# Stationary weight pieces all written 64 bytes into their slot of the split ring

## The chip, the core and the metric

The kernel runs on one core of a Trainium2 chip. The metric is device time in microseconds, the median of several executions of the whole program. Beside the timed runs there is one profiled execution, from which every duration below is read.

## The reference, cut to what matters

Two transformer blocks run one after the other on 256 tokens of width 2048, in float32. Nearly all the work is a chain of products of activations and weights:

```
h = rmsnorm(x, pre_mix_g);  proj = h @ w_in            # q_a k_a v_a q_b k_b v_b f_b, two attentions
x = x + rmsnorm(concat(o_a, o_b) @ w_out, post_mix_g)
h = rmsnorm(x, pre_ffn_g);  u = causal_dwconv(h @ w_up) # 2048 -> 2 x 5632
x = x + rmsnorm((gelu(gate) * val) @ w_down, post_ffn_g)
...
h = rmsnorm(x, norm_mix); proj = h @ w_in_2             # stick-breaking attention, GLA, SGU
x = x + (mix * silu(gate)) @ w_out_2
x = x + cross_attention(x, mem)                         # w_xq, w_xkv, w_xo
return rmsnorm(x, final_norm)
```

## The kernel before, in words

**Three products for one.** Each float32 operand is split into a high part in the type fp32r and a remainder, also fp32r. `three` (lines 1485 to 1489) issues three matmuls for each product: high by high (L1487), high by low (L1488), low by high (L1489). Each matmul instruction brings its own load of the stationary operand (LDWEIGHTS, engine PEld in the profile).

**The ring.** Weights stream from memory in pieces of 128 x 1024 floats (512 KB), in the order of the table `PLAN`. A piece goes through one of four slots: the sync engine loads it into `raw`, ScalarE copies it to `w_hi` as fp32r (L464), VectorE writes the remainder to `w_lo` (L891), and TensorE multiplies. ScalarE may write a slot of `w_hi` when TensorE is done with the piece that was there four pieces earlier (`mm_done`), and the sync engine may refill `raw` when `lo_ready` has counted. A slot of `w_hi` and `w_lo` has 1024 + `ROOM` floats, and `PIECE_AT` says how many floats from the slot's head piece u begins. `place(u, ...)` hands that number to the split on ScalarE, to the split on VectorE and to TensorE's `group`.

**Two kinds of groups.** In a group of mode "T" the weights are stationary (128 x 128) and the activations, kept transposed in `hT_hi` and `hT_lo`, move, 256 columns a matmul: kv_a, q_a, q_b, k_b, w_up, gla_qk, sb_q, sb_k, xk and xq, 35 groups of 8 pieces and 192 matmuls each, and kv_a with 4 pieces and 96. In a group of mode "tok" the activations are stationary and the weights move, 512 columns a matmul. In both, the loops of a group run over its pieces, the two 128-row chunks of a piece, and the four (T) or two (tok) output tiles. A T piece is 24 matmuls, a tok piece 12.

**Where the pieces lie before.** tok pieces start at the slot's head (0 floats). kv_a starts there too, read with `wide(w_hi, j, 4, 256)` at L1564. The other T groups have offsets of their own in `AT`: q_a 4 and 8 floats, q_b 12 and 20, k_b 16 and 28, w_up 24 (all 22 groups), gla_qk 32, sb_q 36 and 40, sb_k 48 and 56, xk 64, xq 60. The small loop behind `PIECE_AT` makes an exception: the first three pieces of w_up, w_down and xq are written ahead by code of the group before, and take that group's offset (0 for w_up and xq; w_up's 24 for the first three of w_down).

**Order around it.** The program is written out by hand, engine by engine. Attention heads (`head`), the GLA levels and the stick-breaking steps are put between the pieces of the projection groups as side work. Behind the last group, xo, come 24 matmuls that read `w_hi` as moving operand from 32 and from 64 floats into a slot (L1869), and six calls of `three` with the stationary operand at 2 floats (L1871). Nothing reads what they write. The final scaling and the four stores of the output (L373) do not wait for them.

**Addresses.** Tensors are laid out in the order of the `keep` and `region` calls. With `ROOM` of 128 a slot is 4608 bytes, nine times 512. From the head of `w_hi` to `hT_hi` there are 44544 bytes, 87 times 512 (the tensors between add up to that with their rounding to 32 bytes). So an offset of 0 floats means that the stationary weights and the moving activations start at the same place modulo 512 bytes, 16 floats that the weights stand 64 bytes further on, 64 floats 256 bytes. `spacer` is a filler that sets this.

Of the kernel before, what the change touches and what calls it, by code (L numbers as in the profile page):

```python
# [24 lines left out]
P = 128  # L25
S = 256
# [27 lines left out]
W = 512  # L54
# [12 lines left out]
GROUP = {}  # L67
for _g, (_name, _n) in enumerate(PLAN):
# [3 lines left out]

ROOM = 128
AT = {GROUP["w_up"][0] + e: 24 for e in range(22)}
AT.update({GROUP["q_a"][0]: 4, GROUP["q_a"][1]: 8, GROUP["q_b"][0]: 12, GROUP["k_b"][0]: 16, GROUP["q_b"][1]: 20,
           GROUP["k_b"][1]: 28, GROUP["gla_qk"][0]: 32, GROUP["sb_q"][0]: 36, GROUP["sb_q"][1]: 40,
           GROUP["sb_k"][0]: 48, GROUP["sb_k"][1]: 56, GROUP["xk"][0]: 64, GROUP["xq"][0]: 60})
PIECE_AT = [AT.get(g, 0) for g, (_, n) in enumerate(PLAN) for _ in range(n)]  # L80
for _name, _before in (("w_up", "w_out"), ("w_down", "w_up"), ("xq", "w_out2")):
    for _j in range(SLOTS - 1):
        PIECE_AT[FIRST_PIECE[GROUP[_name][0]] + _j] = AT.get(GROUP[_before][0], 0)


def place(u, i=None, step=0):

    return PIECE_AT[u + (0 if i is None else i * step if isinstance(i, int) else step)]
# [17 lines left out]
def build(nc, A, out):  # L106
    with ExitStack() as ctx:
# [3 lines left out]
        def region(specs):  # L111

            with ExitStack() as scope:
                return [scope.enter_context(nc.sbuf_tensor(n, shape, dt)) for n, shape, dt in specs]

        def keep(name, shape, dt=F32):
            return ctx.enter_context(nc.sbuf_tensor(name, shape, dt))

        x_tok = keep("x_tok", [P, NB, D])
        raw = keep("raw", [P, SLOTS, PIECE])  # L120
        w_hi = keep("w_hi", [P, SLOTS, PIECE + ROOM], F32R)
        w_lo = keep("w_lo", [P, SLOTS, PIECE + ROOM], F32R)
        ident = keep("ident", [P, P])
# [3 lines left out]
        (conv,) = region([("conv", [P, 4, 2 * FFT], F32)])  # L127
        (gate_up,) = region([("gate_up", [17, S], F32)])
        keep("conv_place", [P, 4, 2 * FFT])
        fr_raw = keep("fr_raw", [P, KC, 16])  # L130
        fr_hi = keep("fr_hi", [P, KC, 16], F32R)
        fr_lo = keep("fr_lo", [P, KC, 16], F32R)
# [2 lines left out]
        idle = ones[:, :].bitcast(BF16)  # L135
        part_sq = keep("part_sq", [P, NB, 8])

        keep("spacer", [P, 24])


        hT_hi, hT_lo = region([("hT_hi", [P, KC, S], F32R), ("hT_lo", [P, KC, S], F32R)])
# [81 lines left out]
        bank = [ctx.enter_context(nc.psum_tensor(f"bank{i}", [P, 512], F32)) for i in range(4)]  # L223
# [54 lines left out]
        def wide(t, s, kcs, w, at=0):  # L278
            return t[:, s, at:at + kcs * w].rearrange("p (k n) -> p k n", k=kcs)
# [1204 lines left out]
        def _(pe):  # L1484
            def three(o, l_hi, l_lo, r_hi, r_lo, start, stop):

                pe.matmul(o, l_hi, r_hi, start=start, stop=False, skip_group_check=True)  # L1487
                pe.matmul(o, l_hi, r_lo, start=False, stop=False, skip_group_check=True)  # L1488
                return pe.matmul(o, l_lo, r_hi, start=False, stop=stop, skip_group_check=True)  # L1489
# [71 lines left out]

            for j in range(4):
                pe.wait_ge(lo_ready, j + 1)
                hi, lo = wide(w_hi, j, 4, 256), wide(w_lo, j, 4, 256)  # L1564
                for c in range(4):
                    k = 4 * j + c
                    pe.wait_ge(loT_done, max(k + 1, 4))
                    for m in range(2):
                        ins = three(bank[m][:, 0:S], hi[:, c, m * P:(m + 1) * P], lo[:, c, m * P:(m + 1) * P],
                                    hT_hi[:, k, :], hT_lo[:, k, :], k == 0, k == KC - 1)  # L1570
                ins.then_inc(mm_done, 1)
# [292 lines left out]
                group(GROUP["xo"][e], "tok", kcs=(2, 2), heads=e == 0)  # L1864


            for at in (32, 64):
                for n in range(12):
                    pe.matmul(bank[4][:, :], hT_hi[:, n, 0:P], w_hi[:, n % 2, at:at + W], start=True, stop=True)  # L1869
            for n in range(6):  # L1870
                three(bank[4][:, 0:S], w_hi[:, n % 2, 2:2 + P], w_lo[:, n % 2, 2:2 + P], hT_hi[:, n, :], hT_lo[:, n, :], True, True)  # L1871


_INS = ['x', 'pre_mix_g', 'w_in', 'b_forget', 'sinks', 'grp_swa_g', 'grp_fox_g', 'w_out', 'post_mix_g', 'pre_ffn_g',
        'w_up', 'conv_w', 'conv_b', 'w_down', 'post_ffn_g', 'mem_2', 'norm_mix_2', 'w_in_2', 'w_gla_gate_up_2',
        'b_gla_gate_2', 'sgu_norm_2', 'w_sgu_2', 'b_sgu_2', 'out_norm_2', 'w_out_2', 'norm_xattn_2', 'norm_mem_2',
# [18 lines left out]
```

## Time and profile before

| | us |
|---|---|
| median of 3 runs (1708.2 to 1708.31) | 1708.29 |
| the profiled execution, its own time | 1710.06 |
| its span, first to last instruction | 1707.9 |

The span is what the profile divides up. The profiled execution took 2.2 us more than its span and 1.8 us more than the median. A matmul's own duration in the profile is a latency: matmuls overlap each other, so what one costs in a stream is the distance from its start to the start of the next.

### The profile page before, as it was taken

To read this page: it belongs to the slowest core of one execution; us is meant where nothing else is said; L and a number is where in the kernel's file an instruction comes from. 1 tells how busy PE (TensorE), PEld (TensorE's weight loads), DVE (VectorE), ACT (ScalarE), POOL (GpSimd) and SP (SyncE) were. 2 spreads that over 40 slices of the span, in tenths; PEclk is the share of its full clock that TensorE was granted. 3 is DMA by queue.
4 is the path that set the end of the run, shared out by engine and by line. 5 is a ranking of instruction groups with operands and counts; after the bars stand their busy time and mean duration, and the time that the engine had idled before them with its cause. 6 is when DMAs were issued, how large, how long until landed. Compare 5 with 4: busy or idle time off the path is not lost.

```text
span 1707.9 us, 28970 instructions
## 1 busy us (share of the span) xinstructions
PE 1680.7 (98%) x11236; PEld 1536.3 (90%) x11236; DVE 1009.6 (59%) x1437; ACT 878.1 (51%) x1264; POOL 21.8 (1%) x46
## 2 busy tenths in 40 slices
PE   8999999989999999999999999989999999999998
PEld 8989998879999999999998888878998888898887
DVE  5466667556666666666664544474656455775555
ACT  6355557455444545444453444353434695745455
POOL 3000000000000000000000000010000000000000
PEclk9999999999999999999999999999999999999999
DMA  7654541545655566656565665555566547655541
GB/s 231 194 159 138 160 137 50 192 153 162 187 184 180 178 194 196 186 187 188 185 205 179 213 194 183 184 154 161 161 175 171 161 149 246 184 172 175 195 148 62
DMA packets 154575, 295.09 MB, mean 173 GB/s; under 512 B 13429, under 2 KB 15625, under 8 KB 153593
## 3 DMA queue, kind: packets, MB, share of 16 engines
q1 hardware_dynamic: 153512, 289.76, 55.1%
q0 software_dynamic: 944, 4.14, 0.7%
q8 instruction: 59, 0.97, 0.2%
q14 instruction: 28, 0.22, 0.0%
q10 hardware_dynamic: 32, 0.01, 0.0%
HBM read 291.51 MB, written 2.10 MB: 172 GB/s over the span
## 4 chain that ended last, share of the span: by engine, by line
PE 96%; DVE 2%; ACT 1%; issue 0%; DMA 0%; SPq 0%; DVEq 0%; ACTq 0%
PE bank L1487 29%; PE bank L1489 29%; PE bank L1488 29%; PE bank L1543 1%; PE upper L1543 1%; PE upper L1629 1%; PE upper L1632 1%; ACT junk L522 1%; PE upper L1646 1%; PE upper L1744 1%; DMA x_tok<-in_x 0%; PE upper L1659 0%; PE upper L1660 0%; PE upper L1869 0%; PE upper L1788 0%
## 5 line engine op out<-in xcount | busy, mean ns | idle before, releaser
L891 DVE TENSOR_TENSOR w_lo<-raw,w_hi 128x1024 fp32r<-128x1024 f32 (+1 forms) x548 | 654.7, 1209 | 551.5 <-ACT w_hi L464 550.1
L464 ACT ACTIVATE w_hi<-raw 128x1024 fp32r<-128x1024 f32 (+1 forms) x548 | 568.3, 1047 | 596.5 <-PE bank L1489 592.2
L1487 PE MATMUL bank<-hT_hi,w_hi 128*128 128x256 f32 x2272 | 639.3, 281 | 0.5 <-DVE hT_lo L922 0.5
L1488 PE MATMUL bank<-hT_lo,w_hi 128*128 128x256 f32 x2272 | 636.8, 280 | 0.0
L1489 PE MATMUL bank<-hT_hi,w_lo 128*128 128x256 f32 x2272 | 636.7, 280 | 0.0
L1487 PEld LDWEIGHTS bank<-hT_hi,w_hi 128*128 128x128 f32 x2272 | 427.9, 188 | 1.8 <-issue 0.9
L1488 PEld LDWEIGHTS bank<-hT_lo,w_hi 128*128 128x128 f32 x2272 | 427.9, 188 | 0.0
L1489 PEld LDWEIGHTS bank<-hT_hi,w_lo 128*128 128x128 f32 x2272 | 427.9, 188 | 0.0
L1487 PE MATMUL bank<-w_hi,hT_hi 128*128 128x512 f32 x672 | 264.8, 394 | 0.0
L1489 PE MATMUL bank<-w_hi,hT_lo 128*128 128x512 f32 x672 | 261.8, 390 | 0.0
L1488 PE MATMUL bank<-w_lo,hT_hi 128*128 128x512 f32 x672 | 261.5, 389 | 0.0
L1489 PEld LDWEIGHTS bank<-w_hi,hT_lo 128*128 128x128 f32 x672 | 126.1, 188 | 26.7
L1487 PEld LDWEIGHTS bank<-w_hi,hT_hi 128*128 128x128 f32 x672 | 126.2, 188 | 25.9 <-issue 0.3
L1488 PEld LDWEIGHTS bank<-w_lo,hT_hi 128*128 128x128 f32 x672 | 126.3, 188 | 25.3
L1487 PE MATMUL bank<-w_hi,g_hi 128*128 128x512 f32 x352 | 137.1, 389 | 0.0
L1489 PE MATMUL bank<-w_hi,g_lo 128*128 128x512 f32 x352 | 137.0, 389 | 0.0
L1488 PE MATMUL bank<-w_lo,g_hi 128*128 128x512 f32 x352 | 137.0, 389 | 0.0
L1487 PEld LDWEIGHTS bank<-w_hi,g_hi 128*128 128x128 f32 x352 | 66.1, 188 | 13.9
L1488 PEld LDWEIGHTS bank<-w_lo,g_hi 128*128 128x128 f32 x352 | 66.1, 188 | 13.8
L1489 PEld LDWEIGHTS bank<-w_hi,g_lo 128*128 128x128 f32 x352 | 66.1, 188 | 13.7
L1128 DVE SCALAR_TENSOR_TENSOR cv_gate<-bank,coef,cv_gate 128x255 f32<-128x255 f32 (+1 forms) x88 | 36.4, 476 | 28.3 <-ACT cv_gate L653 28.0
L1128 DVE SCALAR_TENSOR_TENSOR cv_val<-bank,coef,cv_val 128x255 f32<-128x255 f32 (+1 forms) x88 | 36.4, 476 | 27.5 <-ACT cv_val L653 27.1
(353 smaller groups left out, 1104.3 us busy)
## 6 DMA issues: line engine op xcount, KB each, us to landing
raw<-in_w_in SPq DMA_DIRECT2D x180, 512.0 KB, 3.8
raw<-in_w_up SPq DMA_DIRECT2D x176, 512.0 KB, 4.4
raw<-in_w_down SPq DMA_DIRECT2D x80, 512.0 KB, 4.5
raw<-in_w_out SPq DMA_DIRECT2D x64, 512.0 KB, 4.4
raw<-in_w_xkv SPq DMA_DIRECT2D x16, 512.0 KB, 4.5
raw<-in_w_down SPq DMA_DIRECT2D x16, 256.0 KB, 3.1
raw<-in_w_xq SPq DMA_DIRECT2D x8, 512.0 KB, 3.8
raw<-in_w_xo SPq DMA_DIRECT2D x8, 512.0 KB, 3.6
```

The costliest lines, as they stand in the source:

```text
L464: act.activation(w_hi[:, s, at:at + n], raw[:, s, 0:n], ACT.Copy).then_inc(hi_ready, 1)
L522: act.activation(jk, src, ACT.Square, accum_out=col).then_inc(done, 1)
L891: dve.tensor_tensor(w_lo[:, s, at:at + n], raw[:, s, 0:n], w_hi[:, s, at:at + n].bitcast(F32), ALU.subtract).then_inc(lo_ready, 1)
L1128: ins = dve.scalar_tensor_tensor(out=cv[:, ft, back:S], in0=ps[:, 0:S - back], scalar=coef[:, e, tap, ft:ft + 1], in1=cv[:, ft, back:S], o ...
L1487: pe.matmul(o, l_hi, r_hi, start=start, stop=False, skip_group_check=True)
L1488: pe.matmul(o, l_hi, r_lo, start=False, stop=False, skip_group_check=True)
L1489: return pe.matmul(o, l_lo, r_hi, start=False, stop=stop, skip_group_check=True)
L1543: ins = pe.transpose(bank[pair_bank(n, q)][:, c % 2 * S + b * P:c % 2 * S + (b + 1) * P], src[:, b, c * P:(c + 1) * P], ident[:, :])
L1629: ins = pe.matmul(o[:, lo:hi], qaT[:, h // 2, b * P:(b + 1) * P], ka2[:, h // 8, h % 2, 0:n], start=True, stop=True)
L1632: pe.matmul(o[:, lo:hi], qbT[:, h // 2, b * P:(b + 1) * P], kbT[:, h // 2, h % 2, 0:n], start=True, stop=False)
L1646: ins = pe.transpose(bank[6][:, c * P:(c + 1) * P], probs[:, s, c * P:(c + 1) * P], ident[:, :])
L1744: ins = pe.matmul(bank[4 + 2 * b + h % 2][:, t * P:(t + 1) * P], src[po:po + HD, 1, t, b * P:(b + 1) * P], src[po:po + HD, 0, t, qb * P:(q ...
```

## The change

The table of single offsets gives way to one rule: all pieces of the ten T groups, kv_a now among them, are written 16 floats (64 bytes) into their slot. tok pieces stay at the head. The exceptions for the first three pieces of w_up, w_down and xq stay as they are written, so the first three of w_up and of xq stay at 0, and the first three of w_down go from 24 floats to 16.

`ROOM` goes from 128 floats to 64. A slot of `w_hi` and `w_lo` is now 4352 bytes, 17 times 256 and so no longer a multiple of 512: slots 1 and 3 now begin 256 bytes off a multiple of 512 from slot 0. Everything behind the ring lies 2048 bytes lower, with two exceptions: `fr_raw`, `fr_hi`, `fr_lo`, `stat` and `part_sq` lie 2016 lower (`fr_spacer` adds 32 bytes ahead of them), and `spacer` gives the 32 bytes back. `hT_hi` and `hT_lo` are again a multiple of 512 bytes from the head of `w_hi`.

The 42 matmuls behind the last group go. No other instruction is added, removed or moved on any engine.

```diff
@@ -72,11 +72,10 @@
-ROOM = 128
-AT = {GROUP["w_up"][0] + e: 24 for e in range(22)}
-AT.update({GROUP["q_a"][0]: 4, GROUP["q_a"][1]: 8, GROUP["q_b"][0]: 12, GROUP["k_b"][0]: 16, GROUP["q_b"][1]: 20,
-           GROUP["k_b"][1]: 28, GROUP["gla_qk"][0]: 32, GROUP["sb_q"][0]: 36, GROUP["sb_q"][1]: 40,
-           GROUP["sb_k"][0]: 48, GROUP["sb_k"][1]: 56, GROUP["xk"][0]: 64, GROUP["xq"][0]: 60})
+
+ROOM = 64
+STATIONARY = ("kv_a", "q_a", "q_b", "k_b", "w_up", "gla_qk", "sb_q", "sb_k", "xk", "xq")
+AT = {g: 16 for name in STATIONARY for g in GROUP[name]}
 PIECE_AT = [AT.get(g, 0) for g, (_, n) in enumerate(PLAN) for _ in range(n)]
 for _name, _before in (("w_up", "w_out"), ("w_down", "w_up"), ("xq", "w_out2")):
     for _j in range(SLOTS - 1):
@@ -127,6 +126,7 @@
         keep("conv_place", [P, 4, 2 * FFT])
+        keep("fr_spacer", [P, 8])
         fr_raw = keep("fr_raw", [P, KC, 16])
@@ -135,7 +135,7 @@
-        keep("spacer", [P, 24])
+        keep("spacer", [P, 16])
@@ -1561,7 +1561,7 @@
             for j in range(4):
                 pe.wait_ge(lo_ready, j + 1)
-                hi, lo = wide(w_hi, j, 4, 256), wide(w_lo, j, 4, 256)
+                hi, lo = wide(w_hi, j, 4, 256, place(j)), wide(w_lo, j, 4, 256, place(j))
                 for c in range(4):
@@ -1864,13 +1864,6 @@
-            for at in (32, 64):
-                for n in range(12):
-                    pe.matmul(bank[4][:, :], hT_hi[:, n, 0:P], w_hi[:, n % 2, at:at + W], start=True, stop=True)
-            for n in range(6):
-                three(bank[4][:, 0:S], w_hi[:, n % 2, 2:2 + P], w_lo[:, n % 2, 2:2 + P], hT_hi[:, n, :], hT_lo[:, n, :], True, True)
```

## Rows read from the trace of the kernel before

**Rows 1.** The page's head, busy shares and chain that ended last, by engine.

```profile
span 1707.9 us, 28970 instructions
PE 1680.7 (98%) x11236; PEld 1536.3 (90%) x11236; DVE 1009.6 (59%) x1437; ACT 878.1 (51%) x1264; POOL 21.8 (1%) x46
...
PE 96%; DVE 2%; ACT 1%; issue 0%; DMA 0%; SPq 0%; DVEq 0%; ACTq 0%
```

**Rows 2.** Groups of instructions: line, engine, tiles xcount | busy us, mean ns | idle.

```profile
L1487 PE MATMUL bank<-hT_hi,w_hi 128*128 128x256 f32 x2272 | 639.3, 281 | 0.5 <-DVE hT_lo L922 0.5
...
L1487 PE MATMUL bank<-w_hi,hT_hi 128*128 128x512 f32 x672 | 264.8, 394 | 0.0
...
L1487 PE MATMUL bank<-w_hi,g_hi 128*128 128x512 f32 x352 | 137.1, 389 | 0.0
```

**Rows 3.** Timeline of PE, k_b's first group, 16 floats: start us, duration.

```profile
165.94 0.28 PE L1488 MATMUL bank<-hT_lo,w_hi 128*128 128x256 f32 x1
...
170.48 0.28 PE L1489 MATMUL bank<-hT_hi,w_lo 128*128 128x256 f32 x1
```

**Rows 4.** Timeline of PE, w_down's second and third group, where weights move.

```profile
942.01 0.39 PE L1487 MATMUL bank<-w_hi,g_hi 128*128 128x512 f32 x1
...
1001.85 0.39 PE L1487 MATMUL bank<-w_hi,g_hi 128*128 128x512 f32 x1
```

**Rows 5.** Timeline of PE, w_up at 24 floats, twenty groups on end.

```profile
408.80 0.28 PE L1487 MATMUL bank<-hT_hi,w_hi 128*128 128x256 f32 x1
...
859.36 0.28 PE L1487 MATMUL bank<-hT_hi,w_hi 128*128 128x256 f32 x1
```

**Rows 6.** Timeline of PE, kv_a at 0 floats.

```profile
17.29 0.28 PE L1488 MATMUL bank<-hT_lo,w_hi 128*128 128x256 f32 x1
...
27.85 0.28 PE L1489 MATMUL bank<-hT_hi,w_lo 128*128 128x256 f32 x1
```

**Rows 7.** Timeline of PE, xk at 64 floats.

```profile
1495.45 0.28 PE L1488 MATMUL bank<-hT_lo,w_hi 128*128 128x256 f32 x1
...
1517.52 0.28 PE L1489 MATMUL bank<-hT_hi,w_lo 128*128 128x256 f32 x1
```

**Rows 8.** Timeline of PE: q_a (4 floats), q_b (12), sb_q (36), sb_k (48).

```profile
34.24 0.28 PE L1487 MATMUL bank<-hT_hi,w_hi 128*128 128x256 f32 x1
...
56.13 0.28 PE L1489 MATMUL bank<-hT_hi,w_lo 128*128 128x256 f32 x1
...
136.46 0.29 PE L1488 MATMUL bank<-hT_lo,w_hi 128*128 128x256 f32 x1
...
141.39 0.28 PE L1489 MATMUL bank<-hT_hi,w_lo 128*128 128x256 f32 x1
...
1189.90 0.28 PE L1487 MATMUL bank<-hT_hi,w_hi 128*128 128x256 f32 x1
...
1200.58 0.28 PE L1489 MATMUL bank<-hT_hi,w_lo 128*128 128x256 f32 x1
...
1240.82 0.28 PE L1488 MATMUL bank<-hT_lo,w_hi 128*128 128x256 f32 x1
...
1251.18 0.28 PE L1489 MATMUL bank<-hT_hi,w_lo 128*128 128x256 f32 x1
```

**Rows 9.** Window of w_up: us; PE, PEld, DVE, ACT, POOL busy; clock, DMA share, GB/s.

```profile
386.00:882.00 496.00, 496.00 (x4228) 496.00 (x4227) 309.05 (x398) 247.33 (x291) 0.00 (x0) 1.00 0.60 185
```

**Rows 10.** Waits: engine, line waited for: us in total, times, longest.

```profile
ACT w_hi L464 <- PE bank L1489: 592.2, 366, 4.4
```

**Rows 11.** Timeline of the matmuls that read 128, then 256 bytes in.

```profile
1696.57 2.96 PE L1869 MATMUL upper<-w_hi,hT_hi 128*128 128x512 f32 x12
...
1700.28 1.98 PE L1869 MATMUL upper<-w_hi,hT_hi 128*128 128x512 f32 x8
```

**Rows 12.** Timeline of the end: stores of the output, last matmul.

```profile
1700.98 2.91 SPq L373 DMA_DIRECT2D out<-mem_tok  x4
...
1704.07 0.28 PE L1489 MATMUL upper<-hT_hi,w_lo 128*128 128x256 f32 x1
```

## Prediction

> **What bounds the kernel now.** I read the head of the page first: TensorE is busy for 98% of the span, and the chain that ended last is 96% TensorE [rows 1]. Busy time alone says little here, because each matmul's 281 ns is a latency that overlaps its neighbours [rows 2]. So I went to the timeline and took distances between starts. In w_up twenty groups follow each other with no gap: 3840 matmuls from 408.80 to 859.36, 450.56 us, 117.3 ns apart [rows 5]. VectorE is busy for 309 and ScalarE for 247 of the 496 us of that stage, the DMA engines for 60%, and the clock is granted in full (1.00, so 2.4 GHz) [rows 9]. The waits say the same from the other side: ScalarE waits 592 us in all for TensorE to free a slot of `w_hi` [rows 10]. TensorE's stream of matmuls is the bound, and the question is what sets the distance between two starts.
>
> **What the distance depends on.** The change moves nothing but addresses, so I compared T groups that differ in the offset of the stationary weights and in nothing else: same shapes, same moving `hT`. For each, first and last row of an unbroken run:
> - 0 floats (kv_a): 88 distances in 10.56 us, 120.0 ns [rows 6].
> - 4 (q_a): 185 in 21.89, 118.3. 12 (q_b, its first two pieces): 40 in 4.93, 123.3. 36 (sb_q): 89 in 10.68, 120.0. 48 (sb_k): 88 in 10.36, 117.7 [rows 8].
> - 24 (w_up): 117.3 [rows 5].
> - 64 (xk): 184 in 22.07, 119.9 [rows 7].
> - 16 (k_b's first group): 40 in 4.54, 113.5 by rows rounded to 10 ns [rows 3].
>
> The offset alone moves the distance by up to 10 ns, and 16 floats is the best by 4. That 113 is a floor and no accident is borne out by the tok groups: 264 matmuls of 512 columns in 59.84 us are 226.7 ns, 0.4427 ns a column [rows 4], and 256 columns at that rate are 113.3. k_b streams at the rate of a tok group, as if its weight loads cost it nothing. I take 113.4.
>
> Here stands a rule against the change. The Trainium skill, "TensorE: Matmul & The Clock Gate", section "Part 2: What happens when you issue a matmul", says that the moving operand and LDWEIGHTS have independent read ports, and that loading the next weights does not steal read bandwidth from the running matmul; by that the address could not matter and the sum would be 0. The trace disagrees: 120.0 against 113.5 ns for the same instruction [rows 3, 6].
>
> **The sum.** Distances saved, down to 113.4:
> - w_up: 21 groups of 192 and the last five pieces of the first (120) are 4152 matmuls, 3.93 ns each [rows 5]: 16.3 us. The first three pieces stay at 0.
> - kv_a: 96 x 6.6 [rows 6]: 0.6.
> - q_a's first group: 192 x 4.9: 0.9. sb_q's first: 192 x 6.6: 1.3. sb_k's first: 192 x 4.3: 0.8 [rows 8].
> - q_b's first: 48 at 123.3 [rows 8] save 0.5; the other 144 I take at 118.7 as below, 0.8. Together 1.3.
> - xk: 192 x 6.5 [rows 7]: 1.2.
> - The second groups of q_a, q_b, k_b, sb_q and sb_k, gla_qk, and the last five pieces of xq, 1272 matmuls, have no row here. Their offsets lie between those that do; 117.3 and 120.0 are the ends [rows 5, 6], 5.0 to 8.4 us. Nothing draws them to one end, so I take the middle, 118.7: 6.7.
> - k_b's first group: 0, it is there already.
>
> Together 29.1 us. Side work breaks the stream some thirty times, and the first few matmuls behind a break run at distances of their own. I take off 0.5 for them, an estimate. **28.6 us.**
>
> **The edits that I cost at nothing.** The 42 matmuls at the end run from 1696.57 to 1704.35, beside the final scaling and the stores. The stores are issued from 1700.98 for 2.91 us, wait for the scaling and not for TensorE, and the span goes on for 3.5 us after the last of the 42 [rows 1, 11, 12]. So the stores cover them; on the path they would be worth up to 7.8 us. The first three pieces of w_down, 36 tok matmuls, now move from 64 bytes in. The trailing matmuls show 233.6 ns (2.96 less the last one's 0.39, over 11) from 128 bytes in and 227.1 (1.98 less 0.39, over 7) from 256 [rows 4, 11]: 36 x 6.9 is 0.25 us, between saved and lost again. Slots 1 and 3 now begin 256 bytes off: the same 227.1 says that moving weights don't mind, and 119.9 at 64 floats beside 120.0 at 0 says that stationary weights see no difference in 256 bytes either [rows 6, 7]. The `fr` tensors' 32 bytes touch 96 matmuls; at the widest spread seen, 10 ns, that is 1 us either way, and 0 is between.
>
> **What the faster stream asks of others.** A T piece of 24 matmuls takes 2.82 us now and would take 2.72. A tok piece of 12 takes 12 x 226.7, also 2.72, and w_down runs unbroken at that [rows 4] with pieces of the same 512 KB. ScalarE's and VectorE's work in a group of w_up, 309/22 = 14.0 us for VectorE, stands against 21.8 [rows 9]. So no wait should open.
>
> The profiled execution is 1710.06; less 28.6 that is 1681.5, a span of 1679.3. It lies 1.8 above the median, so the median should come to 1708.29 - 28.6 = **1679.7 us**, in its own range of 1676.5 to 1683 (the unseen groups' ends, the `fr` matmuls, the settling).
>
> **The rivals.**
> - *The pattern doesn't settle in w_up.* At 12 floats q_b ran at 123.3, though its neighbours at 4 and 24 ran near 118 [rows 5, 8]: a stream can hold more than one pattern. k_b's run began after a break; w_up's pieces at 16 floats come straight out of pieces at 0, and the twenty-two groups have no break in which to find the good one. If w_up stays near 117.3, its 16.3 us are not had: 1708.3 - 12.3 = 1696. Against it: w_up's 117.3 is itself reached from pieces at 0, and is not the 120 of those [rows 5, 6].
> - *Conflicts go by 512 bytes.* Then slots 0 and 2 are as k_b was and slots 1 and 3 are at 320 bytes, an offset that no row has. Half of the gain: 1694. Against it stand 0 and 64 floats, alike to 0.1 ns [rows 6, 7].
> - *Slower.* The same, with 320 bytes as bad as the worst row. Half of 6816 T matmuls at 123.3 instead of about 118 lose 18 us against the 14.3 that the other half gains, and if moving weights in slots 1 and 3 fell to 233.6 as well, half of the tok matmuls (3 x 672, and 4 x 264 in w_down) would lose 6.9 each, 10.6 [rows 2, 8, 11]: 1708.3 - 14.3 + 18 + 10.6 = 1722.6. It decides from 122.2 ns in slots 1 and 3 on, or 119.1 with the tok loss. Against it again rows 7 and the 227.1 of [rows 11].
> - *No change.* The 113.5 belongs to k_b's neighbourhood, not to its offset: heads run beside it on the other engines. Then it does nothing elsewhere: 1708. That is also what the skill's rule of the independent ports gives. Against it: q_b runs in the same neighbourhood at 123.3 [rows 8].
>
> **Chances.** The forecast 0.77; w_up unsettled 0.09; half the slots 0.05; no change 0.04; slower 0.05. The forecast's own range holds less than 8 in 10, so the range reaches to the first two rivals: 1676.5 to 1696.5. A measurement of this kernel tells about 0.2%, 3.4 us, from no change: faster 0.91, same 0.04, slower 0.05.
>
> **What would show it.** In the profile after: twenty groups of w_up in 20 x 192 x 113.4 = 435.5 us; the same 113 in kv_a, xk and sb_q, in all four slots alike; tok groups still at 226.7; the first three pieces of w_up and xq still at 120; no wait of TensorE for `w_lo`; the stores about 28 us earlier. Wrong would be a distance of 117 or more in w_up, two distances that alternate from piece to piece (slots), or a tok group above 227.

## The result, and the profile after

| | before | after |
|---|---|---|
| median, us | 1708.3 (6 runs, 1708.2 to 1709.96) | 1701.28 (6 runs, 1700.42 to 1703.46) |
| the profiled execution, its own time | 1710.06 | 1703.46 |
| its span | 1707.9 | 1701.4 |

The ratio is 0.9958, with a 95% interval of 0.9945 to 0.9971: 7.0 us faster, where 28.6 were forecast. The time lies 4.8 us above the range's upper end. The direction was right; three quarters of the gain are missing.

The page's head, chain and the groups of T matmuls and of their weight loads (line, engine, tiles xcount | busy us, mean ns | idle):

```profile
span 1701.4 us, 28886 instructions
PE 1667.3 (98%) x11194; PEld 1523.6 (90%) x11194; DVE 1008.9 (59%) x1437; ACT 877.7 (52%) x1264; POOL 21.8 (1%) x46
...
PE 95%; DVE 2%; ACT 1%; issue 0%; DMA 0%; ACTq 0%; SPq 0%; DVEq 0%
...
L1487 PE MATMUL bank<-hT_hi,w_hi 128*128 128x256 f32 x2272 | 638.9, 281 | 0.5 <-DVE hT_lo L922 0.3
...
L1487 PEld LDWEIGHTS bank<-hT_hi,w_hi 128*128 128x128 f32 x2272 | 433.1, 191 | 1.9 <-issue 0.8
L1488 PEld LDWEIGHTS bank<-hT_lo,w_hi 128*128 128x128 f32 x2272 | 427.4, 188 | 0.0
```

TensorE is the bound as before, and a matmul's latency is still 281 ns [rows 1, 2]. One thing stands out: the weight loads of L1487 take 191 ns in the mean and those of L1488 188. In w_up, from the fourth piece on, each load of L1487 takes 192 ns, and those of the other two products 188.

The timeline of w_up, twenty groups on end (start us, duration):

```profile
405.60 0.28 PE L1487 MATMUL bank<-hT_hi,w_hi 128*128 128x256 f32 x1
...
857.86 0.28 PE L1487 MATMUL bank<-hT_hi,w_hi 128*128 128x256 f32 x1
```

3840 distances in 452.26 us are 117.78 ns. Before, at 24 floats, they were 117.33 [rows 5]. The stage that was to give 16.3 us became 1.7 us slower, though its weights now stand where k_b's stood at 113.5 [rows 3]. The two groups of q_a, with the same offset, the same shapes and the same moving `hT`, show it side by side:

```profile
33.98 0.28 PE L1489 MATMUL bank<-hT_hi,w_lo 128*128 128x256 f32 x1
...
54.04 0.28 PE L1489 MATMUL bank<-hT_hi,w_lo 128*128 128x256 f32 x1
...
55.96 0.28 PE L1488 MATMUL bank<-hT_lo,w_hi 128*128 128x256 f32 x1
...
77.04 0.28 PE L1487 MATMUL bank<-hT_hi,w_hi 128*128 128x256 f32 x1
```

The first group has 177 distances in 20.06 us, 113.3 ns; the second 179 in 21.08, 117.8. No long stretch of this trace lies between: **at 16 floats a stream runs in one of two patterns**, 113.33 ns or 117.78, and keeps to it. Over the whole trace, by the mean distance of each group:

| at 16 floats, after | ns | saved, us | forecast, us |
|---|---|---|---|
| kv_a, q_a's first, sb_k's first | 113.3 to 113.8 | 2.3 | 2.3 |
| gla_qk, second groups of sb_q and sb_k | 113.4 to 113.5 | 2.9 | 3.0 |
| q_b's first (one stretch of four at 117.8) | 114.6 | 0.9 | 1.3 |
| q_b's second (three stretches of four at 117.8) | 116.7 | 0.4 | 1.0 |
| q_a's and k_b's second, sb_q's first, xk, xq (behind its three pieces at 0) | 117.8 | 1.5 | 5.2 |
| w_up | 117.8 | -1.8 | 16.3 |

(Each unseen group is put at 1.0 us of forecast, xq at 0.6, its share of their 6.7 together.) The saved column comes to 6.2 us, against 6.6 between the two profiled executions. The rest of the kernel did what the forecast left it:

```profile
940.60 0.39 PE L1487 MATMUL bank<-w_hi,g_hi 128*128 128x512 f32 x1
...
1000.44 0.39 PE L1487 MATMUL bank<-w_hi,g_hi 128*128 128x512 f32 x1
```

264 distances of w_down in 59.84 us are 226.7 ns, as in [rows 4]. The wait of ScalarE for a free slot is 588.0 us [rows 10] and the stores are issued at 1694.42 [rows 12], 6.6 us earlier:

```profile
ACT w_hi L464 <- PE bank L1489: 588.0, 364, 4.4
```

```profile
1694.42 2.90 SPq L373 DMA_DIRECT2D out<-mem_tok  x4
```

### The profile page after: what moved, and what is told of

Read it like the earlier page. It is cut to its first block, busy times and chain, and to the rows that moved or that the text cites. A ratio compares the mean times of both kernels' runs of the same rounds, so it can differ in the third digit from the quotient of the medians.

```text
span 1701.4 us, 28886 instructions
## 1 busy us (share of the span) xinstructions
PE 1667.3 (98%) x11194; PEld 1523.6 (90%) x11194; DVE 1008.9 (59%) x1437; ACT 877.7 (52%) x1264; POOL 21.8 (1%) x46
## 4 chain that ended last, share of the span: by engine, by line
PE 95%; DVE 2%; ACT 1%; issue 0%; DMA 0%; ACTq 0%; SPq 0%; DVEq 0%
PE bank L1487 29%; PE bank L1488 29%; PE bank L1489 29%; PE bank L1543 1%; PE upper L1629 1%; PE upper L1632 1%; PE upper L1543 1%; ACT junk L522 1%; PE upper L1646 1%; PE upper L1744 1%; DVE hT_lo L922 0%; DMA x_tok<-in_x 0%; DVE w_lo L891 0%; PE upper L1660 0%; PE upper L1659 0%
## 5 line engine op out<-in xcount | busy, mean ns | idle before, releaser
L464 ACT ACTIVATE w_hi<-raw 128x1024 fp32r<-128x1024 f32 (+1 forms) x548 | 568.4, 1047 | 592.8 <-PE bank L1489 588.0
L1487 PE MATMUL bank<-hT_hi,w_hi 128*128 128x256 f32 x2272 | 638.9, 281 | 0.5 <-DVE hT_lo L922 0.3
L1488 PE MATMUL bank<-hT_lo,w_hi 128*128 128x256 f32 x2272 | 636.2, 280 | 0.0
L1489 PE MATMUL bank<-hT_hi,w_lo 128*128 128x256 f32 x2272 | 636.2, 280 | 0.0
L1487 PEld LDWEIGHTS bank<-hT_hi,w_hi 128*128 128x128 f32 x2272 | 433.1, 191 | 1.9 <-issue 0.8
L1488 PEld LDWEIGHTS bank<-hT_lo,w_hi 128*128 128x128 f32 x2272 | 427.4, 188 | 0.0
L1489 PEld LDWEIGHTS bank<-hT_hi,w_lo 128*128 128x128 f32 x2272 | 427.1, 188 | 0.0
L1487 PE MATMUL bank<-w_hi,hT_hi 128*128 128x512 f32 x672 | 264.7, 394 | 0.0
L1489 PE MATMUL bank<-w_hi,hT_lo 128*128 128x512 f32 x672 | 261.8, 390 | 0.0
L1488 PE MATMUL bank<-w_lo,hT_hi 128*128 128x512 f32 x672 | 261.5, 389 | 0.0
L1489 PEld LDWEIGHTS bank<-w_hi,hT_lo 128*128 128x128 f32 x672 | 126.1, 188 | 26.7
L1487 PEld LDWEIGHTS bank<-w_hi,hT_hi 128*128 128x128 f32 x672 | 126.2, 188 | 25.9 <-issue 0.3
L1488 PEld LDWEIGHTS bank<-w_lo,hT_hi 128*128 128x128 f32 x672 | 126.2, 188 | 25.4
L1487 PE MATMUL bank<-w_hi,g_hi 128*128 128x512 f32 x352 | 137.1, 389 | 0.0
L1489 PE MATMUL bank<-w_hi,g_lo 128*128 128x512 f32 x352 | 137.0, 389 | 0.0
L1488 PE MATMUL bank<-w_lo,g_hi 128*128 128x512 f32 x352 | 137.0, 389 | 0.0
L1488 PEld LDWEIGHTS bank<-w_lo,g_hi 128*128 128x128 f32 x352 | 66.1, 188 | 13.9
L1487 PEld LDWEIGHTS bank<-w_hi,g_hi 128*128 128x128 f32 x352 | 66.1, 188 | 13.8
L1489 PEld LDWEIGHTS bank<-w_hi,g_lo 128*128 128x128 f32 x352 | 66.1, 188 | 13.7
```

Source lines behind the costliest of these rows:

```text
L464: act.activation(w_hi[:, s, at:at + n], raw[:, s, 0:n], ACT.Copy).then_inc(hi_ready, 1)
```

## The experiments

The leading theory after the result: the offset decides which patterns a stream can have, and what TensorE did just before decides which of them it takes. In w_up that is the stretch of three pieces at 0 floats, 120.0 ns, from which it came out at 117.78. The rivals: the new slot distance, and something in w_up's surroundings that holds the slow pattern.

**1. The slots as before.** The changed kernel with the old slot length and spacers.

```diff
-ROOM = 64
+ROOM = 128
-        keep("fr_spacer", [P, 8])
-        keep("spacer", [P, 16])
+        keep("spacer", [P, 24])
```

> The changed kernel with the old layout: ROOM 128 and the fillers of before, so that slots are 4608 bytes apart again, with all T pieces at 16 floats. Theory A (two self-sustaining patterns at 16 floats, 113.3 and 117.8 ns, and the entry into a stretch picks one): no dependence on the slot distance, w_up again at 117.8 as it again enters from pieces at 0 floats; 1698 to 1704 us, the spread from other stretches that pick anew. Theory B (the new slot distance spoiled k_b's pattern): w_up at 113.3, 1684 us.

Measured 1703.81 us, ratio to before 0.9968 (0.9955 to 0.998), w_up again at 117.78. The slot distance isn't the cause. gla_qk now ran at 117.8 and xk at 113.4, the opposite of the changed kernel. The slots are not needed for that either: in experiment 3, which touches w_up alone, both came out so again.

**2. No pieces at 0 ahead of w_up.** The first three pieces of w_up and xq go to 16 floats too (and with them those of four tok groups of w_out and w_out2).

```diff
+for _name in ("w_out", "w_up", "w_out2", "xq"):
+    for _g in GROUP[_name][0::2][:2 if _name in ("w_out", "w_out2") else 1]:
+        for _j in range(SLOTS - 1):
+            PIECE_AT[FIRST_PIECE[_g] + _j] = 16
```

> The changed kernel, with the first three pieces of w_up and of xq at 16 floats too (and with them, since loops share the code, the first three pieces of the first and third group of w_out and w_out_2, which move). w_up now enters from the transposes of the norm instead of from pieces at 0. Theory A (the entry picks): all 22 groups of w_up run alike, either at 113.3 (then 1683 us) or at 117.8 (then 1701 us), no mixture. Theory C (w_up's surroundings, steady splits on both engines and DMA at 60%, do not let 113.3 stand): 117.8 and 1701 us for certain, or a start at 113.3 that falls back within a few groups.

Nine executions of one program gave two times: 1683.26, 1683.57 and 1684.62, and six from 1700.41 to 1702.68. The profiled one was of the upper kind, with all of w_up at 117.78. So the kernel was run again, to catch the other:

> The kernel whose first three pieces of w_up and xq stand at 16 floats too, once more. If its two clusters of times are w_up in its two patterns (4224 matmuls, 4.44 ns each, 18.8 us), every execution lies either at 1683 to 1686 or at 1700 to 1703 and none between, and the profiled one shows w_up at 113.33 ns from its first group to its last if it lies in the lower cluster, at 117.78 if in the upper. If the clusters come from something else (memory, the neighbours on the chip), the profiled execution's distance in w_up need not go with its time, and times between the clusters are to be had.

Ten executions: six from 1681.55 to 1685.62, four from 1702.49 to 1704.12, none between. The profiled one took 1684.02. In its timeline w_up's second group and its last begin here:

```profile
404.01 0.28 PE L1491 MATMUL bank<-hT_hi,w_hi 128*128 128x256 f32 x1
...
839.21 0.28 PE L1491 MATMUL bank<-hT_hi,w_hi 128*128 128x256 f32 x1
```

The same 3840 distances take 435.20 us, 113.33 ns, and from the sixth matmul of w_up's first group to the end of its last every distance is 113 or 114 ns. In the first execution, of the same program with the same addresses:

```profile
405.07 0.28 PE L1491 MATMUL bank<-hT_hi,w_hi 128*128 128x256 f32 x1
...
857.10 0.28 PE L1492 MATMUL bank<-hT_lo,w_hi 128*128 128x256 f32 x1
```

3838 distances in 452.03 us, 117.78. The page of the quick execution shows the weight loads of L1487 without the 3 ns:

```profile
span 1681.9 us, 28886 instructions
...
L1491 PEld LDWEIGHTS bank<-hT_hi,w_hi 128*128 128x128 f32 x2272 | 426.8, 188 | 2.3 <-issue 1.2
L1492 PEld LDWEIGHTS bank<-hT_lo,w_hi 128*128 128x128 f32 x2272 | 427.5, 188 | 0.0
```

4224 matmuls by 4.44 ns are 18.8 us, the gap between the two kinds. The address alone does not set the time. In both executions the pattern is there by the sixth matmul: w_up's first five distances are 202, 117, 117, 123 and 118 ns in the quick one, 201, 117, 119, 117 and 118 in the other. Behind pieces at 0, all 22 timed executions (of the changed kernel and of experiments 1 and 6) are of the upper kind. (The medians, 1701.03 and 1684.83, and the ratios, 0.9919 and 0.9905, only tell how many of each kind fell in; over both runs 9 of 19 were quick.)

**3. A foreign matmul between groups of w_up.** TensorE's loop over w_up is written out, and ahead of some groups stand a few extra matmuls: `short_load` loads only 16 columns of weights, `long_move` moves 512 columns, with both operands from `hT_hi`, `stay_warm` reads idle data, `turn_ident` transposes, `same_place` takes both operands from `hT_hi`, at the same place modulo 512 bytes. The number in a call says how many matmuls.

```diff
-            with pe.Fori(1, 11) as i:
+            def short_load(n):
+                for k in range(n):
+                    pe.matmul(bank[4][0:16, 0:S], fr_hi[:, k, :], hT_hi[:, k, :], start=True, stop=True)
...
+            def same_place(n):
+                for k in range(n):
+                    pe.matmul(bank[4][:, 0:S], hT_hi[:, 0, 0:P], hT_hi[:, k, :], start=True, stop=True)
...
+            kicks = {3: lambda: short_load(1), 5: lambda: short_load(3), 7: lambda: long_move(1), 9: lambda: long_move(3),
+                     11: lambda: stay_warm(4, 1), 13: lambda: stay_warm(4, 4), 15: lambda: turn_ident(1), 17: lambda: turn_ident(4),
+                     19: lambda: same_place(3)}
+            for i in range(1, 11):
                 for e in range(2):
+                    if 2 * i + e in kicks:
+                        kicks[2 * i + e]()
                     group(GROUP["w_up"][e], "T", i, 16)
```

> The changed kernel, TensorE's loop over w_up written out, and before every second group from the fourth on one to four matmuls put in that are not needed: with a 16-column load, with 512 moving columns, bf16, transposes, and T matmuls whose load stands at the same place modulo 512 bytes as what moves. Theory A: after some of them the stream goes over to 113.3 and stays there for the two groups until the next one, after others 117.8; the time falls by 0.85 us for each group at 113.3, 0 to 16 us in all. Theory C: 117.8 in all groups, or back to it within a group; 1701 to 1703 us.

Measured 1692.5 us, 0.9909 (0.9895 to 0.9923). The timeline around the first kick, one short load, and around the last, three `same_place`:

```profile
427.73 0.28 PE L1487 MATMUL bank<-hT_hi,w_hi 128*128 128x256 f32 x1
...
450.11 0.28 PE L1488 MATMUL bank<-hT_lo,w_hi 128*128 128x256 f32 x1
...
450.34 0.28 PE L1694 MATMUL upper<-hT_hi,fr_hi 128*16 128x256 f32 x1
450.46 0.28 PE L1487 MATMUL bank<-hT_hi,w_hi 128*128 128x256 f32 x1
...
472.11 0.28 PE L1489 MATMUL bank<-hT_hi,w_lo 128*128 128x256 f32 x1
...
801.12 0.52 PE L1702 MATMUL upper<-hT_hi 128*128 128x256 f32 x3
801.48 0.28 PE L1487 MATMUL bank<-hT_hi,w_hi 128*128 128x256 f32 x1
...
824.09 0.28 PE L1487 MATMUL bank<-hT_hi,w_hi 128*128 128x256 f32 x1
```

Ahead of the short load 190 distances take 22.38 us, 117.8 ns; behind it 191 take 21.65, 113.3. All sixteen groups up to `same_place` stay there, and behind it 192 take 22.61, 117.8 again. One matmul switches the stream within its own stage, and the kicks of other kinds up to `same_place` leave it switched: the surroundings don't hold the slow pattern.

**4. Which matmul leads where.** The same loop, with `same_place` ahead of every second group to bring the slow pattern back, and the kicks from there.

```diff
+            kicks = {3: lambda: same_place(3), 4: lambda: short_load(1), 5: lambda: same_place(3), 6: lambda: long_move(1),
+                     7: lambda: same_place(3), 8: lambda: long_move(3), 9: lambda: same_place(3), 10: lambda: stay_warm(4, 1),
+                     11: lambda: same_place(3), 12: lambda: stay_warm(4, 4), 13: lambda: same_place(3), 14: lambda: turn_ident(1),
+                     15: lambda: same_place(3), 16: lambda: turn_ident(4), 17: lambda: same_place(1), 18: lambda: short_load(1),
+                     19: lambda: same_place(1), 20: lambda: short_load(3)}
```

> The kernel of the first kicks, but with the stream sent to 117.8 ahead of every second group of w_up (three T matmuls whose load stands at the same place modulo 512 bytes as what moves; one only in the last two cases), and a group later one of eight kicks. Theory A1 (only a short load leads out): back to 113.3 after the 16-column loads, at 117.8 after 512 moving columns, bf16 and transposes. Theory A2 (any matmul that is not at the same place leads out): 113.3 after every kick. Between 1693 and 1702 us.

1704.03 us, 0.9972 (0.9961 to 0.9982). Mean distance of the group behind each kick:

```
same_place 3 or 1 (9 times)            117.8
short_load 1 (twice), long_move 1, 3   113.3 to 113.4
stay_warm 1, turn_ident 4              113.4
stay_warm 4, turn_ident 1, short_load 3   117.8
```

Neither expected rule holds: it isn't the kind of matmul nor simply that there is one. The pattern ahead counts too: the same `stay_warm` 4, `turn_ident` 1 and `short_load` 3 left a stream at 113.3 as it was in experiment 3. So the third form asks whether the outcome is chance or fixed: six `same_place` matmuls, then the same foreign ones, each twice.

```diff
+            after = ([(short_load, n) for n in (1, 2, 3, 4, 0)] * 2
+                     + [(long_move, 1), (long_move, 2), (stay, 1), (stay, 2)] * 2)
+            def kick(q):
+                same_place(6)
+                what, n = after[q - 3]
+                what(n)
```

> The kernel of the kicks, with another table: ahead of each of 18 groups of w_up six T matmuls at the same place modulo 512 bytes, then at once one, two, three, four or no short loads, then the same five again; one or two matmuls of 512 moving columns, one or two bf16 matmuls, then the same four again. Theory G (the matmuls just ahead fix which pattern follows): the same pattern both times in nine of nine pairs, 117.8 after none, 113.3 after one short load. Theory H (the moment picks): pairs that differ. About 1 us paid at each place, between 1700 and 1718 us.

1706.61 us, 0.9988 (0.9977 to 0.9998). Short loads 1, 2, 3 and 4: 113.3; none: 117.8; long moves 1 and 2: 113.3; `stay_warm` 1: 113.3, 2: 117.8. The second time all nine came out as the first. Behind the same six matmuls at 120.0 ns, the foreign ones that follow fix the pattern, as far as nine pairs of one execution can tell.

**5. Other offsets, the same kicks.** The kernel before, w_up at 24 floats, with experiment 3's kicks.

> The kernel before, w_up at 24 floats, with TensorE's loop written out and the nine kicks of the changed kernel. Theory E (the offset sets which distances can stand, the entry picks among them; 24 floats has no 113.3): 117.3 in all groups after all kicks, 1709 us. Theory F (the offset is nothing, the entry all): 113.3 after the 16-column loads here too, as much as 13 us faster.

1713.57 us, 1.0031 (1.0019 to 1.0043). w_up's second group, and the one behind a single `stay_warm`:

```profile
407.49 0.28 PE L1487 MATMUL bank<-hT_hi,w_hi 128*128 128x256 f32 x1
...
429.78 0.28 PE L1488 MATMUL bank<-hT_lo,w_hi 128*128 128x256 f32 x1
...
634.64 0.28 PE L1487 MATMUL bank<-hT_hi,w_hi 128*128 128x256 f32 x1
...
655.05 0.28 PE L1488 MATMUL bank<-hT_lo,w_hi 128*128 128x256 f32 x1
```

190 distances of 117.3 ns, then 172 of 118.7. None of the nine kicks brings 113.3. So the offset does set which patterns there are: 24 floats has two of its own, and 113.3 is seen at 16 floats alone. (The short load's own weights stand 32 bytes otherwise against `hT_hi` in this kernel; the other kicks are the same.) The counterpart, the changed kernel with w_up alone at 24:

```diff
-AT = {g: 16 for name in STATIONARY for g in GROUP[name]}
+AT = {g: 24 if name == "w_up" else 16 for name in STATIONARY for g in GROUP[name]}
```

> The changed kernel, with w_up back at 24 floats. w_up's 4152 matmuls go from 117.8 to 117.3: 1.9 us faster than the changed kernel, 1699.4 us. If w_up had cost nothing in the change: 1701.3.

1698.9 us, 0.9947 (0.9933 to 0.9961), 2.4 us below the changed kernel. That fits a cost of 1.8 us for the move of w_up, but the medians don't show it by themselves: q_a's second group and xk also ran at 113.4 here, 1.7 us that no edit brought. What shows it is the distance, 117.33 again against 117.78.

**6. Pieces at 0 ahead of groups that ran well.**

```diff
+for _g in (GROUP["q_a"][0], GROUP["gla_qk"][0], GROUP["sb_q"][1], GROUP["sb_k"][0], GROUP["sb_k"][1]):
+    for _j in range(SLOTS - 1):
+        PIECE_AT[FIRST_PIECE[_g] + _j] = 0
```

> The changed kernel, with the first three pieces at 0 floats, as in w_up, in five groups that ran at 113.3 after the change: q_a's first, gla_qk, sb_q's second and both of sb_k. Theory A: the first three pieces at 120.0, then 117.8 until the stream is next broken (to the end in q_a and gla_qk, to the side work behind the fourth piece in the others), about 1 us lost in each of the first two and 0.6 in the others, 1704 us. Theory C: 113.3 from the fourth piece on, 0.5 us each, 1703.5 us; the profile tells the two apart, not the time.

1706.2 us, 0.9988 (0.9979 to 0.9996). All five groups fell to 117.8 behind their three pieces at 120. In sb_q and sb_k they also stayed there behind the side work, where a new start had been expected: a break need not end a pattern.

**7. Short loads where the stream is slow.** One `short_load` each behind the third piece of w_up, xk and xq, and ahead of q_a's second group and sb_q's stretches.

```diff
             group(1, "T")
             to_tokens()
+            short_load(1, 7)
             group(2, "T")
...
-                group(GROUP["w_up"][e], "T", 0, 16, first=2 if e == 0 else None)
+                group(GROUP["w_up"][e], "T", 0, 16, first=2 if e == 0 else None,
+                      side=lambda j: short_load(1) if e == 0 and j == 2 else None)
```

> The changed kernel with six single matmuls put in that are not needed, each with a stationary operand of 16 columns, at free places of TensorE's stream: behind the third piece of w_up, of xk and of xq, ahead of q_a's second group, ahead of sb_q's first group and behind the side work in it. Theory A, with what the kicks showed (a load of 16 columns brings the stream to 113.3, where it stays): w_up at 113.3 from the fourth piece of its first group to its end, 21.6 groups of 0.85 us; q_a's second group and sb_q's first 0.85 each, xk and xq half a us each, 21 us in all, 1680 us, and no second cluster of times near 1701. Theory C (w_up cannot hold 113.3) has fallen. Theory D (it was TensorE's loop being written out that did it): w_up at 117.8 here, where the loop stands again, 1698 us.

1687.22 us, 0.9877 (0.9861 to 0.9892). w_up and xq went from 120.0 to 113.3 behind their load. TensorE's loop over w_up stands here as in the changed kernel, so writing it out was not what helped in experiment 3. xk ran at 113.3 too, but so it did ahead of its load, which changed nothing there:

```profile
1475.52 0.28 PE L1487 MATMUL bank<-hT_hi,w_hi 128*128 128x256 f32 x1
...
1482.88 0.28 PE L1489 MATMUL bank<-hT_hi,w_lo 128*128 128x256 f32 x1
1482.99 0.28 PE L1672 MATMUL upper<-hT_hi,fr_hi 128*16 128x256 f32 x1
```

q_a's second and sb_q's first group stayed at 117.8, and sb_q's second and sb_k followed them. In these places the load stood behind transposes, tok matmuls or side work. Wherever it worked it stood in a running stream of T matmuls: at 120.0 here, at 117.8 in experiments 3 and 4. So in the next kernel the first piece of q_a's second group and two pieces of sb_q's first go to 0 floats, with the short load behind them:

```diff
+for _u in (FIRST_PIECE[GROUP["q_a"][1]], FIRST_PIECE[GROUP["sb_q"][0]], FIRST_PIECE[GROUP["sb_q"][0]] + 4):
+    PIECE_AT[_u] = 0
...
-            group(2, "T")
+            group(2, "T", side=lambda j: short_load(1, 7) if j == 0 else None)
...
-                      side=lambda j, n=n: gla_side(4 * n + j // 2) if j % 2 else None)
+                      side=lambda j, n=n: gla_side(4 * n + j // 2) if j % 2 else short_load(1) if n == 0 and j in (0, 4) else None)
```

> The kernel with the short loads, but in q_a's second group and in both halves of sb_q's first the short load no longer stands ahead: the first piece is at 0 floats and the short load behind it, as it is in w_up. Theory G (a stream at 120.0 and one short load behind it is what leads to 113.3): the rest of these stretches at 113.3, and what follows sb_q's first group (three more groups of sb_q and sb_k) keeps it over the side work between, as it kept 117.8; with 0.4 us paid at each of the three places, 3 us faster than the kernel before it, 1684 us. Theory H (what picks is the timing of the moment): as before at these places, 1687 us.

1681.64 us, 0.9843 (0.9829 to 0.9857), 26.7 us faster than before and 19.6 faster than the changed kernel. w_up from its second group to its last:

```profile
span 1679.5 us, 28898 instructions
...
404.87 0.28 PE L1489 MATMUL bank<-hT_hi,w_hi 128*128 128x256 f32 x1
...
839.96 0.28 PE L1491 MATMUL bank<-hT_hi,w_lo 128*128 128x256 f32 x1
```

3839 distances in 435.09 us, 113.33 ns. q_a's second group and sb_q's first now run at 113.3 behind their load, and sb_q's second and sb_k keep that. Six matmuls more than the changed kernel has, 0.12 us each by the rows of experiment 3, and three pieces at 0 bring back nearly all that was forecast; 1.7 us of it is luck, as gla_qk and xk ran at 113.4 without a load's help. All nine executions of the two kernels with the loads took 1680.2 to 1688.1 us; none lies some 18 us higher, as 10 of 19 did in experiment 2.

**8. The 42 matmuls at the end.** The kernel before without them.

```diff
-            for at in (32, 64):
-                for n in range(12):
-                    pe.matmul(bank[4][:, :], hT_hi[:, n, 0:P], w_hi[:, n % 2, at:at + W], start=True, stop=True)
-            for n in range(6):
-                three(bank[4][:, 0:S], w_hi[:, n % 2, 2:2 + P], w_lo[:, n % 2, 2:2 + P], hT_hi[:, n, :], hT_lo[:, n, :], True, True)
```

> The kernel before without the 42 matmuls behind its last group. Covered by the stores, as the prediction had it: no difference, within 0.1%. If they were on the path: up to 7.8 us faster.

1708.79 us against 1708.8, 1.0001 (0.9992 to 1.001): nothing, as costed.

## Why the prediction was wrong

**The step that failed** is "the offset alone moves the distance by up to 10 ns, and 16 floats is the best by 4", with 113.4 ns then put into every term of the sum. One group had been seen at 16 floats, and in one pattern [rows 3]. That the offset doesn't fix the distance stood in the trace before: q_b's first group is at 12 floats throughout, its first two pieces ran at 123.3 [rows 8], and its next two, behind a head, at 117.7:

```profile
143.52 0.28 PE L1487 MATMUL bank<-hT_hi,w_hi 128*128 128x256 f32 x1
...
148.70 0.28 PE L1489 MATMUL bank<-hT_hi,w_lo 128*128 128x256 f32 x1
```

These are 44 distances in 5.18 us. The offset sets which patterns there are (experiments 3 and 5), not which one a stream is in: that is set by what TensorE did just ahead (2, 3, 4 and 6). w_up's term came to -1.8 us instead of 16.3; the other terms to 8.0 instead of 12.8 (before the 0.5 for settling), because q_a's and k_b's second groups, most of q_b's second, sb_q's first, xk and xq also ran at 117.8. Of the 8.0, 0.85 is luck: gla_qk ran at 113.4, and in seven other traces at 16 floats at 117.8.

**The first rival was what happened**, in w_up. It named the mechanism and the place: more than one pattern, and w_up's pieces at 16 coming out of pieces at 0 with no break behind. But a break is no cure: q_a's second group starts behind one and ran at 117.8 in the changed kernel. It got 0.09, on the ground that w_up's 117.3 at 24 floats was also reached from 0. That ground was weak: at 24 floats no run shows the good pattern, whatever stood ahead (experiment 5), so [rows 5] could not tell whether w_up would find it. Its price of 1696 was also 5 us low: it let every other group settle, and took w_up as unchanged where it lost 1.8 us.

**What held.** 113.33 ns is the lowest distance that a stream of T matmuls held in any trace, half of a tok group's 226.67; w_up at the floor takes 435.2 us (experiment 2), where 435.5 was forecast. The tok groups, the first three pieces of w_up at 120.0 and the slots (experiment 1) are as forecast. The tail is worth 0 (experiment 8). No new wait opened at the higher rate: with w_up at 113.33 the DMA and both splits kept up (experiment 7). The rivals on 512 bytes fall with experiment 1, and "no change" too: 113.3 also comes where no head runs beside it, in w_up (experiment 2).

The rule of the Trainium skill ("TensorE: Matmul & The Clock Gate", section "Part 2: What happens when you issue a matmul"), that the moving operand and the weight load have read ports of their own and that the load takes no read bandwidth from the running matmul, was taken to mean that addresses can't matter, and gave no change. This case disagrees with that: 120.0, 117.78 and 113.33 ns for one instruction, by address and by start. Whether the two reads get in each other's way, or something else goes by the address, no run shows. Section "Back-to-back issue gap" of the same page says that in a stream of loads and matmuls both set the spacing; the traces fit that without proving it. At 120.0 the loads of all three products take 192 ns, at 117.78 those of one (L1487 in w_up, L1489 in q_a's second group), at 113.33 none; but at 24 floats all three take 188 in the mean, and the distance is still 117.33.

**What stays open** is how the state is carried. No run shows why a pattern outlives the side work in sb_q and sb_k while q_b's second group goes slow behind the same head in every trace at 16 floats. Nor is it known which phase of load against stream is the good one, or what makes w_up's start behind transposes come out one way or the other from execution to execution.

## What to carry to other kernels

A distance read from one stretch is one pattern of a stream, not a property of an address: before putting it into a sum, look for another stretch with the same address and another start. (k_b's group had four stretches, all at 113.4 and all behind a head; q_b's at 12 floats would have shown it.) At w_up's size, ask what comes right before the stretch. A single program with two clusters of times, and none between, is a sign of it; a page whose weight loads differ by line (191 and 188 ns) is another, though not a sure one: the two patterns at 24 floats don't show it. When a long stream sits in the slow pattern, one foreign matmul with a short weight load, set into the running stream, can move it over for a tenth of a microsecond.

## What was not expected of the hardware

- Stationary and moving operands at the same place modulo 512 bytes give 120.0 ns in every trace here; with the weights 64 bytes further on it is 113.33 or 117.78, with 96 bytes 117.33 or 118.67. In the changed kernel the first three pieces of w_up:

```profile
385.94 0.28 PE L1489 MATMUL bank<-hT_hi,w_lo 128*128 128x256 f32 x1
...
389.90 0.28 PE L1489 MATMUL bank<-hT_hi,w_lo 128*128 128x256 f32 x1
```

33 distances in 3.96 us, 120.0.

- A pattern lasts. 4152 matmuls of w_up, and in the changed kernel three groups of sb_q and sb_k over the five breaks of side work within them, keep what they began with.
- It differs between executions of one program (1681.6 to 1685.6 or 1700.4 to 1704.1 us), and short groups differ between kernels that don't touch them: gla_qk ran at 113.4 in the changed kernel and at 117.8 in experiments 1, 2 and 3, xk at 117.8 in the changed kernel and at 113.4 in experiments 1 and 3; xk differed between the two profiled executions of experiment 2's program, too. Some 0.85 us a group of such scatter is in every time here, and a difference of a microsecond or two between two kernels of this kind says little.
